# A hybrid decoder step on one core: the last sample's scores moved behind the prompt's last values, and small products of TensorE widened

### What is the reference?

```python
h = rmsnorm(x, norm_ffn1[l]);  x = x + 0.5 * swiglu_ffn(h, ...)          # D_FF = 2816
h = rmsnorm(x, norm_mix[l]);   proj = h @ w_in[l]
o_rwkv, wkv_last = rwkv7_mix(p_rwkv, wkv0[l], ...)                        # 8 heads of 64, matrix state
q_lat, q_rope, c_kv, k_rope = mla_project(proj[..., RWKV_PROJ:], ...)
o_lat = attend(l, q_lat, q_rope, c_kv, k_rope)                            # samples: 2048 past tokens in pages
o_mla = einsum('bthc,chd->bthd', o_lat, mla_w_uv[l])
x = x + concatenate([o_rwkv, o_mla], -1) @ w_out[l]
x = x + memory_cross_attend(rmsnorm(x, norm_cross[l]), ...)               # 4 heads, 256 memory tokens
h = rmsnorm(x, norm_ffn2[l]);  x = x + 0.5 * swiglu_ffn(h, ...)

# inside rwkv7_mix, after the scan over the state:
mean = o.mean(-1);  var = ((o - mean) ** 2).mean(-1)                      # group norm, per head
o = ((o - mean) * rsqrt(var + GN_EPS)) * gn_w + gn_b
out = (o + sum(r * k * r_k, -1) * v) * g
```

### Which lines change?

The scores of the last sample (index 7) move behind the values of the sample before it and of the last prompt unit. The products of the samples' new tokens (`fresh`), the turn of the sample vectors, the second pair of gate rows, and on VectorE the new-token steps, `rises(0)` and the receptance-key product, move from behind those scores to in front of them or right behind their maxima. Two of the four products that raise the prompt's latents stand between the last scores and their turn. The eight joining products of the samples repeat their operand eight times and write 64 columns, of which one column of each eight is read. The group norm's reciprocal roots are spread over the heads by products with 128 rows, of which 120 are cleared. The first turn inside the solve moves in front of that level's second product. Unread products are added at five places, the last of them at the end of each layer.

```diff
--- before.py
+++ after.py
@@ -344,7 +344,7 @@
         lora = Region(r.tensor, r.at, r.end).take(NT)
         so_tok = r.take(NJ * P)
         gate, bonus = w1, small[:, 0:NJ * NT].rearrange("p (j t) -> p j t", j=NJ)
-        r8 = p[0:H, 12, :]
+        r8, r8_rows = p[0:H, 12, :], p[:, 12, :]
         mixT = hT
 
         def pages(b, g):
@@ -1084,8 +1084,11 @@
                 prompt_scores(0)
                 for b in range(NS):
                     if b == NS - 1:
-                        wait_apart(pe, signal("proj_out").at(18))
-                        fresh()
+                        pe.wait_ge(*signal("olat_out").at(units))
+                        wait_apart(pe, signal("sv_tok_ready").at(1))
+                        up_values(0)
+                        up_values(1)
+                        keep_warm(1, 2)
                     if 0 < b <= units:
                         prompt_turn(b - 1)
                     if b == units:
@@ -1097,19 +1100,22 @@
                     if b == 0:
                         dense(tiles[0])
                     turn(b)
-                    if b < NS - 1:
+                    if b < units:
                         scores(b + 1)
-                    else:
+                    if b == NS - 1:
                         tp(bank[0][0:NS, 0:P], s_bias)
                         signal("stats_turned").by(tp(bank[0][0:NS, P:2 * P], s_sum))
-                        turn_vectors()
-                        pe.wait_ge(*signal("gate_out").at(1))
-                        gate_rows(2)
                     if 0 < b <= units:
                         prompt_values(b - 1)
                     if tiles:
                         dense(tiles[0 if b else 1])
                     values(b)
+                    if b == units:
+                        fresh()
+                        turn_vectors()
+                        pe.wait_ge(*signal("gate_out").at(1))
+                        gate_rows(2)
+                        scores(b + 1)
                     if b == 0:
                         key_norm(0)
                         key_norm(1)
@@ -1120,25 +1126,23 @@
                         key_norm(3)
                     for n in tiles[1 if b else 2:]:
                         dense(n)
-                pe.wait_ge(*signal("olat_out").at(units))
-                wait_apart(pe, signal("sv_tok_ready").at(1))
-                up_values(0)
-                up_values(1)
+                up_values(2)
+                pe.wait_ge(*signal("gate_out").at(2))
+                up_values(3)
+                keep_warm(1, 1)
                 wait_apart(pe, signal("s_weights").at(1))
                 signal("weights_turned").by(
                     tp(bank[2][:, 2 * P:2 * P + NS], s_wide.rearrange("p g r h -> p (g r h)"), NS))
-                up_values(2)
+                keep_warm(1, 1)
                 pe.wait_ge(*signal("s_picked").at(1))
                 wait_apart(pe, signal("o_rows").at(NS))
-                out = bank[0][:, 0:NS * H]
-                nc.tensor.matmul(out, s_tok, s_fresh.rearrange("p b h -> p (b h)"), start=True, stop=False,
+                out = bank[0][:, 0:512].rearrange("p (b r h) -> p b r h", b=NS, r=NS)
+                nc.tensor.matmul(out[:, :, 0, :], s_tok, s_fresh.rearrange("p b h -> p (b h)"), start=True, stop=False,
                                  skip_group_check=True)
                 for b in range(NS):
-                    last = nc.tensor.matmul(out[:, b * H:b * H + H], s_o[:, b, :], s_pick[:, b, :], start=False,
+                    last = nc.tensor.matmul(out[:, b], s_o[:, b, :], s_pick[:, b:b + 1, :].broadcast_to([P, NS, H]), start=False,
                                             stop=b == NS - 1, skip_group_check=True)
                 signal("s_mixed").by(last)
-                pe.wait_ge(*signal("gate_out").at(2))
-                up_values(3)
 
             def rwkv():
                 solve()
@@ -1234,6 +1238,10 @@
                         k = 2 * (n - 1) + T + 1
                         wait_apart(pe, signal("level_ready").at(k))
                         wait_apart(pe, signal("x_out").at(k))
+                        if n == 1 and T == 1:
+                            wait_apart(pe, signal("tok_out").at(2))
+                            keep_warm(2, 1)
+                            between(1)
                         if n == 1:
                             wait_apart(pe, signal("tok_out" if T == 0 else "mk_out").at(1))
                         for j, o, cc in each_tile():
@@ -1241,7 +1249,8 @@
                             last = mm(bank[3 * T][rows_of(cc), cols_of(m)], Ml[T][rows_of(cc), m, :],
                                       X[T][rows_of(cc), m, :])
                         signal("y_ready").by(last)
-                    between(n)
+                    if n > 1:
+                        between(n)
                     for T in range(2):
                         k = 2 * (n - 1) + T + 1
                         wait_apart(pe, signal("y_out").at(k))
@@ -1322,7 +1331,7 @@
                     back = c("bc8", NJ)
                     for j in range(NJ):
                         b, at = (1, j * width) if late else ((2, 7)[j // 2], j % 2 * width)
-                        last = mm(bank[b][:, at:at + width], back[0:H, j, :], r8[:, n])
+                        last = mm(bank[b][:, at:at + width], back[:, j, :], r8_rows[:, n])
                     signal("gn_spread").by(last)
 
                 def new_keys(n):
@@ -1533,6 +1542,7 @@
                 mix_out()
                 cross()
                 ffn(1)
+                keep_warm(4, 7)
             use_register(pe)
             where["phase"] = "after"
             pe.wait_ge(*signal("pair_read").at(-1))
@@ -1717,8 +1727,6 @@
                 shares(0)
                 for m in range(NS):
                     if m == NS - 1:
-                        act.wait_ge(*signal("sv_turned").at(1))
-                        run(sv_tok[0:6 * NS, :], bank[3][0:6 * NS, 0:512], done="sv_tok_ready")
                         act.wait_ge(*signal("s_gaps").at(1))
                         run(s_share.rearrange("p a h -> p (a h)"), s_share.rearrange("p a h -> p (a h)"), ACT.Exp,
                             "s_shares")
@@ -1731,7 +1739,7 @@
                     if m == 0:
                         act.wait_ge(*signal("kk_raw").at(1))
                         run(w2.rearrange("p a b -> p (a b)"), kk.rearrange("p a b -> p (a b)"), ACT.Square, "kk_squared")
-                    if m < NS - 1:
+                    if m < units:
                         shares(m + 1)
                     if 0 < m <= units:
                         latents(m - 1)
@@ -1746,8 +1754,12 @@
                         run(spare[:, 0:1], spare[:, 0:1], ACT.Exp)
                     if m in (units - 1, units):
                         decay_powers(m - units + 1)
+                    if m == units:
+                        act.wait_ge(*signal("sv_turned").at(1))
+                        run(sv_tok[0:6 * NS, :], bank[3][0:6 * NS, 0:512], done="sv_tok_ready")
+                        gate_rows(2)
+                        shares(m + 1)
                 inverse_powers(0)
-                gate_rows(2)
                 inverse_powers(1)
                 for j in range(NJ):
                     act.wait_ge(*signal("omla_ready").at(j + 1))
@@ -2223,7 +2235,8 @@
                             copy(sv[:, :, n, :], src[:, :, SEQ:NT])
                         dve.wait_ge(*signal("sv_decay").at(1))
                         copy(sv[:, :, 0, :], rr[:, :, SEQ:NT], "sv_ready")
-                        rises(0)
+                        dve.wait_ge(*signal("lora_ready").at(2))
+                        clear(r8_rows)
 
                 units = len(UNITS)
                 def sample_maxima(b):
@@ -2240,16 +2253,6 @@
                 sums(1)
                 for b in range(NS):
                     tiles = SLOT_TILES.get(b, ())
-                    if b == NS - 1:
-                        dve.wait_ge(*signal("snew_ready").at(1))
-                        tt(s_new, bank[6][0:NS, 0:H * NS].rearrange("p (h b) -> p h b", h=H),
-                           over(ident[0:NS, 0:NS], NS, H, NS), ALU.mult)
-                        total(s_ext[:, SLOTS, :], s_new)
-                        ts(s_ext[:, SLOTS, :], s_ext[:, SLOTS, :], -MLA_SCALE, ALU.mult)
-                        copy(s_tok, bank[6][0:NS, 128:128 + CL])
-                        chain(nc.vector.memset(s_total[:, SLOTS, :], 1.0))
-                        clear(s_wide.rearrange("p g r h -> p (g r h)"))
-
                     if b == 0:
                         evict(tiles[0])
                         shift(tiles[0])
@@ -2264,13 +2267,24 @@
                     copy(s_pt[:, b % 2, :, :].rearrange("p (i g) h -> p i g h", i=4),
                          bank[2][:, 0:512].rearrange("p (i g r h) -> p i g r h", i=4, g=4, r=4)[:, :, :, 0, :],
                          "pt_out")
-                    if b < NS - 1:
+                    if b < units:
```

(16 more changed lines are left out.)

### What does the profiler show before the change?

How to read it: one execution, slowest core, us unless ns; L and a number is a source line. 1 busy time by engine, 2 the same in 40 slices (tenths; PEclk the granted TensorE clock), 3 DMA queues, 4 the chain that set the end, 5 groups by cost and what they waited for, 6 DMA issues and landing times.

```text
span 1678.3 us, 39932 instructions
## 1 busy us (share of the span) xinstructions
PE 1641.2 (98%) x15054; PEld 1495.1 (89%) x15054; DVE 1152.2 (69%) x2218; ACT 379.1 (23%) x982; POOL 107.8 (6%) x153
## 2 busy tenths in 40 slices
PE   7999999999999999999999999999899999999998
PEld 6999997768887889999999999877798878899997
DVE  7887766778581338887788877567776621688877
ACT  3221015342101312220032210262420023122201
POOL 0000000134000000000000000012420010000000
PEclk9999999999999999999999999999999999999999
DMA  6643734661267454452535547346504683444443
GB/s 228 236 157 152 270 126 148 209 207 59 107 236 274 168 199 137 166 217 96 214 128 204 190 155 260 122 146 217 196 4 163 232 309 131 174 161 167 169 139 120
DMA packets 70024, 293.41 MB, mean 175 GB/s; under 512 B 8569, under 2 KB 35386, under 8 KB 41586
## 3 DMA queue, kind: packets, MB, share of 16 engines
q1 hardware_dynamic: 60258, 235.33, 39.6%
q0 software_dynamic: 9616, 56.16, 9.2%
HBM read 282.86 MB, written 8.59 MB: 174 GB/s over the span
## 4 chain that ended last, share of the span: by engine, by line
PE 90%; DVE 6%; issue 1%; SPq 1%; ACT 0%; DMA 0%; DVEq 0%; ACTq 0%
PE bank L701 48%; PE bank L436 36%; DVE arena L1903 3%; PE bank L1149 3%; PE bank L439 1%; PE bank L896 1%; SPq L516 1%; DVE sq L1903 0%; DMA arena<-in_pages 0%; DVE ring_b L2109 0%; DVE sq L1921 0%; PE bank L1137 0%; DVE rstd L1947 0%; DVE arena L1918 0%; DVE arena L1907 0%
## 5 line engine op out<-in xcount | busy, mean ns | idle before, releaser
L701 PE MATMUL bank<-arena 128*128 128x132 f32 x3104 | 392.5, 276 | 0.0
L701 PEld LDWEIGHTS bank<-arena 128*128 128x128 f32 x3104 | 369.8, 190 | 0.8 <-ACT sq L1596 0.7
L1903 DVE TENSOR_TENSOR arena<-arena 128x512 f32<-128x512 f32 (+6 forms) x467 | 247.5, 530 | 58.1 <-ACT arena L1601 40.2
L1596 ACT ACTIVATE sq<-bank 128x132 f32<-128x132 f32 (+1 forms) x352 | 107.0, 307 | 442.5 <-PE bank L701 440.3
L436 PE MATMUL bank<-arena 64*64 64x64 f32 (+6 forms) x3712 | 192.0, 272 | 11.2 <-DMA arena<-in_pages 5.5
L436 PEld LDWEIGHTS bank<-arena 64*64 64x64 f32 (+3 forms) x3712 | 150.6, 135 | 45.9 <-issue 34.6
L701 PE MATMUL bank<-hT,arena 128*128 128x132 f32 x1344 | 179.0, 276 | 3.0 <-ACT sq L1596 3.0
L436 PE MATMUL bank<-arena,ring_c 128*128 128x264 f32 (+1 forms) x768 | 174.0, 385 | 1.4 <-ACT arena L1572 1.4
L436 PEld LDWEIGHTS bank<-arena,ring_c 128*128 128x128 f32 x768 | 144.9, 190 | 28.6 <-issue 5.1
L436 PE MATMUL bank<-hT,ring_c 128*128 128x264 f32 x704 | 168.2, 396 | 0.0
L701 PEld LDWEIGHTS bank<-hT,arena 128*128 128x128 f32 x1344 | 164.2, 190 | 3.6 <-ACT sq L1596 1.9
(11 more groups left out here) (184 smaller groups left out, 1669.3 us busy)
## 6 DMA issues: line engine op xcount, KB each, us to landing
ring_c<-in_blocks SPq DMA_DIRECT2D x56, 1024.0 KB, 4.9
ring_a<-in_ffn_gu SPq DMA_DIRECT2D x46, 1024.0 KB, 4.9
arena<-in_ffn_gu SPq DMA_DIRECT2D x40, 1024.0 KB, 4.8
ring_b<-in_ffn_down SPq DMA_DIRECT2D x32, 1024.0 KB, 5.0
arena<-in_pages SPq DMA_DIRECT2D x136, 144.0 KB, 3.6
ring_b<-in_ffn_down SPq DMA_DIRECT2D x16, 768.0 KB, 5.6
arena<-in_mem_k POOLq DMA_DIRECT2D x8, 1024.0 KB, 8.1
arena<-in_mem_v POOLq DMA_DIRECT2D x8, 1024.0 KB, 6.6
```

The source lines that it names most:

```text
L701: last = nc.tensor.matmul(out, tile_of(weights, k), rhs, start=start and k == 0, stop=stop and k == len(operands) - 1, skip_group_check=True)
L1596: signal(f"copied{k}").by(nc.scalar.activation(out, in_, ACT.Copy), times)
L1903: chain(nc.vector.tensor_tensor(out, a, b, op), out_of(done))
```

### How fast was the old version?

| | |
|---|---|
| time, median of 3 | 1677.72 us (1675.53 to 1679.99) |
| the profiled execution's own time | 1679.85 us |
| its span | 1678.3 us |
| mean granted clock of TensorE | 0.988 |
| TensorE busy | 1641.2 us, 98% |
| VectorE busy | 1152.2 us, 69% |
| ScalarE busy | 379.1 us, 23% |
| GpSimd busy | 107.8 us, 6% |
| HBM, over the span | 174 GB/s |

### What was expected?

The prediction took TensorE, busy 98% of the span, as the bound, with VectorE's chain deciding at the joint; 6 + 5.5 + 1 - 2, about 10 us, gave 1668 us, range 1660 to 1676.

### Faster or slower?

The kernel now needs 0.72% less time.

The change makes the kernel faster: 1667.0 us median (1666.35 to 1668.1) against 1678.86 us (1675.53 to 1680.22) beside it, a ratio of 0.9928 with a 95% interval of 0.9912 to 0.9944. The profiled execution took 1667.38 us.

A forecast was written before the change was run, and what follows sets the result against it.

The forecast's parts named there:

- The group norm: Output projection behind the eight-row matrix instructions: with 128 rows the clock stays up, 3 us per layer, 6 us in all.
- The joint: Mixing stage, last sample's attention through the solve: VectorE's chain shortens by 2.8 us per layer, 5.5 us in all.
- VectorE's work taken from behind the last scores: Mixing stage: of 4.70 us of copies, rises and new-token steps, 2.5 us per layer are saved before the pages land.
- the receptance-key product: VectorE, in front of the solve's masks: moving this multiplication into a wait saves 1.27 us per layer.
- late scores: Mixing stage, last sample: its scores start later behind the gate rows, costing 1 us per layer.
- a higher clock elsewhere: Places not named: a higher granted clock may give 1 us in all.
- The unread products: Added TensorE work, nine per layer at 0.36 us each, mostly in waits: 2 us taken back in all.
- the rival in which they stood in the path: Clock falls as before, nine unread products per layer (3.2 us) delay, late scores eat joint's gain: 1684 us; slower, chance 0.05.

### Why was the prediction right?

The forecast was 1668 us, and 1667.0 us were measured. Two causes carry the gain: the 128 rows, behind which the clock no longer falls after the group norm, and the new order of the joint of the mixing stage. In the profiled executions the group norm's stretches of the two layers gave 6.0 of 12.5 us, and the joint gave 5.85. By the medians the rows are worth 3.6 to 5.0 us and all the rest 6.1 to 7.5.

**The group norm: right in mechanism, too large by the medians.** The prediction took 3 us per layer, because TensorE was fully busy at a granted clock of 0.50, its level of 1.2 GHz, for at least six microseconds behind sixteen matrix instructions with eight rows. With 128 rows the clock stayed at 1.00 and the stretch shrank by 2.6 us in the first layer, where TensorE then waited 0.7 us for a weight block, and by 3.4 us in the second. Giving the changed kernel its eight rows back cost 5.0 us (1672.01), and giving the kernel before only the 128 rows brought 3.6 us (1674.47, against 1678.08 beside it); the forecast had 6. The page on TensorE of the Trainium skill, "TensorE: Matmul & The Clock Gate", section "HAM oscillation — how this bites in real kernels", sums its rule up as the absence of long idle gaps on TensorE; that does not cover this case, for TensorE was busy for 2.00 of 2.00 us in the window in which the clock fell, and in each of the seven windows ahead of it.

**One condition of it was left out.** The prediction treated the fall as certain. In a kernel with the new order and everything else narrow, the profiled execution kept its clock at 1.00 behind both group norms in spite of the eight rows and took 1668.54 us, while that kernel's median was 1671.84. In every profiled execution with 128 rows the clock stayed up behind the group norm, ten layers in all; with eight rows it fell in four of six layers. So the rows alone moved the median by less than the 6.8 us by which the profiled stretches shrank. The same page, section "What's actually happening", says that the number of slow matrix instructions differs between runs of one kernel; the executions here agree: of that one kernel with the new order, six had mean granted clocks of 0.991 to 0.995.

**The joint: the total right, its parts not.** The prediction had 2.8 us per layer: 2.5 us of VectorE's work taken from behind the last scores, 1.27 us for the receptance-key product, less 1 us for late scores.
- The product was sized right. Putting it back in front of the solve's masks lengthened the joint by 1.30 and 1.05 us and took the time to 1669.42 us, 2.4 us up.
- The work behind the scores did shrink as foretold: from the scaled maxima to TensorE's products with the last sample's values it is 2.44 us (1178.49 to 1180.93) against 4.70, 2.3 us less where 2.5 were forecast. But at the joining products nothing of it was left in the second layer. Counted from the input projection's last long stretch, the scores end 1.7 us later (1177.60 less 1052.78 against 1182.90 less 1059.80), where 1 us was forecast, and from the products with the last sample's values to the end of the joining products it takes 5.82 us against 5.26. These 0.6 us are unread products around the turn of the last weights: without any unread product it is 5.19 us (1181.19 to 1186.38). The joining products end at 133.97 us where they had ended at 133.98, in the first layer 0.8 us earlier. So the second layer's 1.8 us came behind them: 1.05 to 1.3 us are the receptance-key product, and the rest was not taken apart (the turn that moved inside the solve was never run alone).
- The gate rows were not what the late scores cost: with the second gate rows moved behind them the scores started 0.9 us earlier, but the turn behind the scores only 0.3 us, because the gate rows then stood in between, and the time stayed (1666.54).

Where the clock did not fall in it, the joint took 181.0 us in the old order (the first layer of the kernel before with 128 rows in the spread) and 178.3 to 179.0 in the new one: 2.0 to 2.7 us, against the 2.8 forecast; the old order has only that one layer without a fall. The rest of the first layer's 4.1 us, about 1.6, fits its clock, which had fallen there before; the prediction gave 1 us to a higher clock elsewhere, without saying where.

**The unread products: mis-sized.** The prediction took 2 us back for them. Without all nine of each layer the kernel took 1667.62 us against 1667.0: no price can be measured. Some stand in waits: TensorE waits 1.01 us behind the second layer's last scores without them, and 0.38 with them. Those around the turn of the last weights do not: without any unread product the joining products ended 133.3 us behind the start of the input projection's long stretch in both layers, with them at 133.9 and 134.0. But the joint up to the end of the solve was no shorter for it (178.73 and 178.53 us without them, 178.52 and 178.75 with them). So the rival in which they stood in the path, at 1684 us, did not come about. They also bring nothing that was measured. At the boundary of the layers the clock stayed at 1.00 in all four profiled executions with them and in one of four without, and a fall there costs 0.5 us at most, because the chain runs through VectorE. The widened joining products were not run alone; with eight rows in the spread, the kernel without them and without the unread products took 1671.84 us, and with both 1672.01.

**The hit is in part luck.** For all but the rows the prediction had 5.5 + 1 - 2, 4.5 us; by the medians it is 6.1 us (1672.01 with eight rows again, against 1678.08 before) to 7.5 (1667.0 changed, against 1674.47 with the rows alone). For the rows it had 6, and they are worth 3.6 to 5.0. The two misses, 1.6 to 3.0 us too little and 1.0 to 2.4 us too much, cancel for the most part in the sum.

### What carries over to other kernels?

Read the granted clock beside the busy share: an engine that is 100% busy may run at half its rate, and the instructions ahead of the fall show what to feed better. Clearing the unused rows and using all 128 cost nothing here (2.41 us for sixteen instructions either way), and it pays only where TensorE sets the end; a clock held up in a stretch that another engine sets is worth little (0.5 us at most at the boundary of the layers). Where a fall comes in some executions and not in others, compare the length of a stretch with and without it, and take the value of the remedy from medians.

### What did the runs show of the hardware that was not expected?

Cleared rows were enough: 120 of the 128 rows hold zeros, and the clock stayed at 1.00 behind such a spread in every profiled layer, while with eight rows it stood at 0.50 for 3.4 to 6.8 us in four of six (worked out from the mean clock of the windows). One fall that lasted about seven microseconds stretched the work by 3.4 to 3.5 us where TensorE was the limit; in the second layer's joint, where VectorE set the pace, a fall moved the stretch by 0.2 us (178.75 against 178.53). Where a fall came matters as much: in the old order, with 128 rows in the spread, it came on the last sample's scores in the second layer, and they took 3.61 us against 1.96 in the first.
